# A software-pipelined attention in a hybrid decoder step: value products per pair of heads, half masks, a longer lag

## The chip, the core and the metric

The kernel runs on one core of one Trainium2 chip. The metric is the device time of one launch in microseconds (us). TensorE (PE) multiplies, VectorE (DVE), ScalarE (ACT) and GpSimd (POOL) do the elementwise work, SyncE (SP) issues weight loads. The kernel is one program with explicit semaphores; each engine works through its own list of instructions in order.

## The reference, cut to what matters

One step of a two-layer decoder trunk, for a prompt of 512 tokens and eight samples of four tokens, D_MODEL 1024, float32. Both layers hold attention that the change touches:

```python
def mem_attend(q, mem_kv):                      # 4 heads of 64, 256 memory tokens
    s = einsum('bthd,bmhd->bhtm', q, mem_kv[:, :, 0]) * (MEM_HEAD_DIM ** -0.5)
    p = softmax(s, axis=-1)
    return einsum('bhtm,bmhd->bthd', p, mem_kv[:, :, 1])

# second layer, 12 query heads over 4 KV heads (three query heads to a KV head)
o_cmp = ...   # over 31 compressed blocks, masked
o_sel = ...   # over selected blocks; with 512 tokens all causal blocks are selected
o_win = ...   # window of 512, causal
o = g[..., 0, :] * o_cmp + g[..., 1, :] * o_sel + g[..., 2, :] * o_win
```

For the prompt, the selected and the window branch are both plain causal attention over up to 512 keys, each with its own keys, values and gate.

## The kernel before, in words

The prompt's attention of a layer is cut into *pairs* ("duos" in the code): one tile of 128 queries for two heads at once, the heads e = 0 and 1 on the two halves of the partitions. The first layer has 8 pairs (2 pairs of heads x 4 query tiles, 256 memory keys). The second has 8 such pairs, then for each of two pairs of KV heads (p) the tiles i = 3, 2, 1, 0 with 128 * (i + 1) keys, for each tile the branches br = 0, 1, for each the three query heads r: 48 tile pairs. Two further pairs (`block_duo`) carry the compressed scores of a whole p in many products of 32 columns. Everything that the two stages do runs through four functions, `pe_att`, `act_att`, `dve_att` and `pool_att`, whose loops have one step k per pair:

- PE: scores of pair k into PSUM banks 2 + 2 * (k % 2) and the next (needs the exponents of k - 2); transposes of the probabilities of pair k - TURN_LAG into banks 6 and 7 (needs them normalised, and the copies of the pair before it done); then value products.
- DVE: row maximum of pair k; reciprocal of the sums of k - 1; copy of the transposed half e = 1 of pair k - TURN_LAG.
- ACT: exponent of pair k, two instructions; copy of the transposed half e = 0 of pair k - TURN_LAG; later the high part of a finished output (`hi`), whose low part DVE takes.
- POOL: normalises (and gates) the probabilities of each pair, one instruction per head.

Transposed probabilities are kept per *unit*: the three query heads of one tile and branch side by side, 384 columns for one chunk of 128 keys (512 columns for the memory heads, four tiles). When a unit's copies are there, the value products of its chunks are laid out over three steps by `att_pieces`, so some steps have none. One value product has 64 columns of weights (the values of a head) and writes 64 partitions; the two heads fill both halves of the output. It is true float32, and each such product stands as two weight loads and two matmuls in the trace. Scores in the second layer are three products in the fp32r type over high and low parts. The causal mask of the last 128 keys is added by a product of a 128 x 128 identity with the mask, one for each head:

```python
for e in range(2):
    yield ps[:, bank + e, n - P:n], ident_r, caus_r, False, True
```

During the memory pairs of the second layer ACT and DVE also prepare the high and low parts of queries and keys of p = 0 (`act_prep`, `dve_prep`, steps 0 to 4), later those of p = 1 in every second of ten steps. `before(eng, k)` at the head of each step calls these. In the first layer, `samples` puts work for the eight samples into steps 2, 3, 4 and 5.

Of the kernel before, what the change touches and what calls it, by code (L numbers as in the profile page):

```python
# [20 lines left out]
F32R = mybir.dt.float32r  # L21
# [5 lines left out]
P = 128  # L27
# [10 lines left out]
HD = 64  # L38
# [103 lines left out]
def build(nc, w, o, scratch):  # L142
    with ExitStack() as ctx:
# [53 lines left out]
        masks_r = sb("masks_r", [P, 512], F32R, at=addr["arena"] + 4 * 5120)  # L197
        q_t_lo = sb("q_t_lo", [P, KA, TOK], F32R, at=addr["arena"] + 4 * 10432)
# [1103 lines left out]
        TURN_LAG, PIECE_LAG = 2, 1  # L1302
# [11 lines left out]
        def att_totals(att):  # L1314
            n, units, outs = len(att["duos"]), len(att["units"]), len(att["outs"])
            return {"scored": n, "max_ready": n, "exp_done": 2 * n, "weight": n, "normed": 2 * n, "turned": 2 * n,
                    "pt_act": n, "pt_dve": n, "summed": units, "hi": outs, "lo": outs}

        def att_pieces(duos, units):

            pieces, pending, k, done = [], [], 0, 0
            while done < len(units) or pending:
                while done < len(units) and units[done]["last_duo"] <= k - TURN_LAG - PIECE_LAG:
                    pending.append([done, 0])
                    done += 1
                here = []
                while pending:
                    n, c = pending[0]
                    chunks = units[n]["chunks"]
                    take = chunks - c if len(pending) > 1 else min(chunks - c, -(-chunks // 3))  # L1330
                    here.append((n, c, c + take))
                    if c + take == chunks:
                        pending.pop(0)
                        units[n]["done_at"] = k
                    else:
                        pending[0][1] = c + take
                    if len(pending) <= 1:
                        break
                pieces.append(here)
                k += 1  # L1340
            return pieces
# [13 lines left out]
        def pe_att(pe, att, sm, before=no_prep):  # L1355
            duos, units, pieces = att["duos"], att["units"], att["pieces"]
            for k in range(max(len(duos) + TURN_LAG, len(pieces))):
# [19 lines left out]
                for n, c0, c1 in pieces[k] if k < len(pieces) else ():  # L1377
                    u = units[n]
                    if c0 == 0:
                        pe.wait_ge(*after(sm, "pt_act", u["last_duo"] + 1))  # L1380
                        pe.wait_ge(*after(sm, "pt_dve", u["last_duo"] + 1))
                        if u["first"] and u["out"] >= 2:
                            pe.wait_ge(*after(sm, "lo", u["out"] - 1))
                        if u["block"] is not None:
                            for out, lhsT, rhs in u["block"](u["out"] % 2):
                                nc.tensor.matmul(out, lhsT, rhs, start=True, stop=False, skip_group_check=True)
                    for c in range(c0, c1):
# [1532 lines left out]
```

## Time and profile before

| what | value |
|---|---|
| median of 3 runs | 1843.62 us (1841.39 to 1846.99) |
| the profiled execution | 1834.3 us, span 1832.5 us |
| PE busy | 1695.9 us, 93% of the span |
| DVE, ACT, POOL busy | 43%, 38%, 25% |
| mean granted clock of PE | 0.965 of full |
| first attention stage | 335.6 to 369.3 us |
| second attention stage | 1176.8 to 1361.2 us |

PE's rows are pipelined: a row lasts longer than its share of the engine, and two products on different halves of the array overlap almost wholly. The distance from start to start tells the cost; the sum of durations does not.

### The profile page before, as it was taken

How to read it: one execution, taken by the hardware profiler on the slowest of the kernel's cores; microseconds unless marked ns; L12 is line 12 of the kernel's file. 1: busy time of each engine (PE TensorE's matmuls, PEld its weight loads, DVE VectorE, ACT ScalarE, POOL GpSimd, SP SyncE). 2: the span in 40 equal slices, each digit the busy share in tenths (PEclk: the TensorE clock that was granted, in tenths of full speed). 3: DMA queues.
4: the chain of work that ended last, by engine and by line, in shares of the span. 5: the costliest groups of instructions: out<-in, count | busy, mean ns of one | idle time of the engine just before them, and what ended most of it. 6: DMA issues, size and time to landing. Idle time of an engine off the chain costs nothing.

```text
span 1832.5 us, 30792 instructions
## 1 busy us (share of the span) xinstructions
PE 1695.9 (93%) x12600; PEld 1522.6 (83%) x12600; DVE 791.9 (43%) x1295; ACT 692.3 (38%) x1327; POOL 451.0 (25%) x508
## 2 busy tenths in 40 slices
PE   2998997898999999999999899889889999999997
PEld 2787996597999999999999655555569899999996
DVE  2798325537222223245212378554544622223225
ACT  3786333325321233224223355445543532133212
POOL 0000132547110011244114101143436510011214
PEclk9999998999999999999999899789899999999998
DMA  7432521622333223322312746200012233322321
GB/s 222 161 129 82 196 91 48 207 70 61 100 92 86 76 92 92 88 74 94 106 51 82 193 197 237 53 1 1 1 47 69 70 92 93 92 72 89 92 69 50
DMA packets 149329, 174.84 MB, mean 95 GB/s; under 512 B 6300, under 2 KB 141608, under 8 KB 146504
## 3 DMA queue, kind: packets, MB, share of 16 engines
q1 hardware_dynamic: 138488, 112.19, 20.6%
q0 software_dynamic: 8656, 60.11, 9.2%
q10 hardware_dynamic: 2080, 1.05, 0.3%
q8 instruction: 76, 1.25, 0.3%
q14 instruction: 29, 0.24, 0.0%
HBM read 166.61 MB, written 15.05 MB: 99 GB/s over the span
## 4 chain that ended last, share of the span: by engine, by line
PE 80%; DVE 11%; ACT 4%; issue 2%; POOL 1%; DMA 1%; SPq 0%; DVEq 0%; ACTq 0%; POOLq 0%; PEldq 0%
PE ps L336 44%; PE ps L317 12%; PE ps L497 4%; PE ps L1009 4%; PE ps L1366 3%; PE ps L1389 2%; DVE resid L614 2%; PE ps L1375 2%; PE ps L965 2%; PE ps L2506 1%; PE ps L2458 1%; DVE w_lo L302 1%; DVE stat L1458 1%; DVE xc_lo L994 1%; DVE rstd L463 1%
## 5 line engine op out<-in xcount | busy, mean ns | idle before, releaser
L336 PE MATMUL ps<-x_hi,w_hi 128*128 128x272 f32 x1248 | 360.0, 288 | 12.2 <-DVEq L252 6.7
L336 PE MATMUL ps<-x_hi,w_lo 128*128 128x272 f32 x1248 | 359.1, 288 | 0.0
L336 PE MATMUL ps<-x_lo,w_hi 128*128 128x272 f32 x1248 | 358.4, 287 | 0.0
L302 DVE TENSOR_TENSOR w_lo<-w_raw,w_hi 128x2048 fp32r<-128x2048 f32 (+1 forms) x94 | 216.8, 2307 | 205.7 <-ACT w_hi L297 205.5
L336 PE MATMUL ps<-h_lo,w_hi 128*128 128x272 f32 x896 | 258.2, 288 | 0.0
L336 PE MATMUL ps<-h_hi,w_hi 128*128 128x272 f32 x896 | 257.8, 288 | 0.0
L336 PE MATMUL ps<-h_hi,w_lo 128*128 128x272 f32 x896 | 257.2, 287 | 0.0
L336 PEld LDWEIGHTS ps<-x_hi,w_hi 128*128 128x128 f32 x1248 | 235.1, 188 | 15.6 <-DVEq L252 9.0
L297 ACT ACTIVATE w_hi<-w_raw 128x2048 fp32r<-128x2048 f32 (+1 forms) x94 | 177.6, 1890 | 162.6 <-PE ps L336 159.2
L336 PEld LDWEIGHTS ps<-x_hi,w_lo 128*128 128x128 f32 x1248 | 235.4, 189 | 0.0
L336 PEld LDWEIGHTS ps<-x_lo,w_hi 128*128 128x128 f32 x1248 | 235.3, 189 | 0.0
L809 POOL TENSOR_TENSOR sq<-tmp 128x544 f32<-128x544 f32 x64 | 74.1, 1159 | 474.5 <-ACT tmp L743 474.3
L336 PEld LDWEIGHTS ps<-h_hi,w_hi 128*128 128x128 f32 x896 | 168.7, 188 | 0.0
L336 PEld LDWEIGHTS ps<-h_lo,w_hi 128*128 128x128 f32 x896 | 168.5, 188 | 0.0
L336 PEld LDWEIGHTS ps<-h_hi,w_lo 128*128 128x128 f32 x896 | 168.3, 188 | 0.0
L776 DVE TENSOR_TENSOR h_lo<-sq,h_hi 128x544 f32 (+1 forms) x64 | 48.0, 752 | 235.1 <-POOL sq L809 235.1
L743 ACT ACTIVATE tmp<-ps 128x544 f32<-128x544 f32 x64 | 39.9, 624 | 214.3 <-PE ps L336 214.3
L317 PE MATMUL ps<-w_hi,x_hi 128*128 128x256 f32 (+1 forms) x408 | 115.1, 282 | 1.4 <-ACT arena L2076 1.2
L985 ACT ACTIVATE xc_hi<-ps 64x256 fp32r<-64x256 f32 x256 | 97.0, 379 | 46.0 <-PE ps L965 43.4
L317 PE MATMUL ps<-w_lo,x_hi 128*128 128x256 f32 (+1 forms) x408 | 114.0, 279 | 0.0
L317 PE MATMUL ps<-w_hi,x_lo 128*128 128x256 f32 (+1 forms) x408 | 114.0, 279 | 0.0
L994 DVE TENSOR_TENSOR xc_lo<-ps,xc_hi 64x256 fp32r<-64x256 f32 x256 | 108.1, 422 | 13.1 <-ACT xc_hi L985 8.2
(408 smaller groups left out, 3266.2 us busy)
## 6 DMA issues: line engine op xcount, KB each, us to landing
w_raw<-in_w_up SPq DMA_DIRECT2D x32, 1024.0 KB, 5.4
w_raw<-in_w_down SPq DMA_DIRECT2D x32, 1024.0 KB, 5.6
out_win_s<-in_cache_win_kv SPq DMA_DIRECT2D x8, 1016.0 KB, 15.6
w_raw<-in_w_in_a SPq DMA_DIRECT2D x7, 1024.0 KB, 5.3
w_raw<-in_w_kv_shared SPq DMA_DIRECT2D x6, 1024.0 KB, 5.0
arena<-in_cache_win_kv POOLq DMA_DIRECT2D x5, 1024.0 KB, 10.5
w_raw<-in_w_mem_kv SPq DMA_DIRECT2D x4, 1024.0 KB, 5.8
w_raw<-in_w_out_a SPq DMA_DIRECT2D x4, 1024.0 KB, 5.1
```

The costliest lines, as they stand in the source:

```text
L297: nc.scalar.activation(w_hi[:, par, 0:n], w_raw[:, par, 0:n], ACT.Copy).then_inc(hi_ready, 1)
L302: nc.vector.tensor_tensor(w_lo[:, par, 0:n], w_raw[:, par, 0:n], w_hi[:, par, 0:n].bitcast(F32), ALU.subtract).then_inc(split_ready, 1)
L317: mm = nc.tensor.matmul(out, lhsT, rhs, start=n == 0, stop=n == len(terms) - 1)
L336: mm = nc.tensor.matmul(ps[:, bank + half, 0:HALF], lhsT, rhs, start=k == 0 and x == 0, stop=k == nk - 1 and x == 2)
L497: mm = nc.tensor.matmul(ps[:, bank, 0:HALF], lhsT, rhs, start=k == 0 and x == 0, stop=k == nk - 1 and x == 2)
L743: nc.scalar.activation(halves(tmp[:, n, :]), ps[:, bank:bank + 2, 0:HALF], ACT.Relu).then_inc(read_act, 1)
L776: nc.vector.tensor_tensor(h_lo[:, j, :], sq[:, n:n + 1, :], h_hi[:, j, :].bitcast(F32), ALU.subtract).then_inc(h_lo_ready, 1)
L809: nc.gpsimd.tensor_tensor(sq[:, n, :], tmp[:, n, :], tmp[:, n, :], ALU.mult).then_inc(sq_h_ready, 1)
L985: ins = nc.scalar.activation(hi, src, ACT.Copy)
L994: ins = nc.vector.tensor_tensor(lo, src, hi.bitcast(F32), ALU.subtract)
L1009: mm = nc.tensor.matmul(out, lhsT, rhs, start=j == 0 and s == 0 and x == 0, stop=j == 1 and s == 7 and x == 2, skip_group_check=True)
L1366: mm = nc.tensor.matmul(out, lhsT, rhs, start=first, stop=last, skip_group_check=True)
```

## The change

The value products are no longer made per unit but per pair: each is 128 columns wide, straight after the pair's own copies. Four things change.

- Values of pair k - 4 are multiplied in step k (VALUE_LAG = 4), so each step has value products; `att_pieces` and the units go. Transposed pairs have three places of 1024 columns each, and a copy waits until the value product three pairs earlier is done.
- TURN_LAG goes from 2 to 3: transposes and copies stand three steps behind the scores.
- ACT's copy of pair k - TURN_LAG stands ahead of the exponent of pair k.
- The mask is added in the scores' arrangement, in two halves of 64 rows: rows 0 to 63 of identity and mask over 128 columns, rows 64 to 127 over the last 64 columns, each once per head on that head's partitions. The operands (`mask_halves`) are written by four ACT copies in steps 5 and 6, in place of one in step 0.

```diff
-        TURN_LAG, PIECE_LAG = 2, 1
+        TURN_LAG, VALUE_LAG, PT_PLACES = 3, 4, 3
-        def pt_place(att, unit, e):
-            u, pitch = att["units"][unit], att["pitch"]
-            at = pitch * (2 * (unit % 2) + e)
-            return att["pt"][:, at:at + u["chunks"] * u["cols"]].rearrange("p (c x) -> p c x", x=u["cols"])
+        def pt_place(att, u, e):
+            at = 1024 * (u["nth"] % PT_PLACES) + 512 * e
+            return att["pt"][:, at:at + u["n"]].rearrange("p (c x) -> p c x", x=P)
...
+                    if u.get("halves"):
+                        pe.wait_ge(halves_ready, 4)
...
-                for n, c0, c1 in pieces[k] if k < len(pieces) else ():
-                    u = units[n]
-                    if c0 == 0:
-                        pe.wait_ge(*after(sm, "pt_act", u["last_duo"] + 1))
-                        pe.wait_ge(*after(sm, "pt_dve", u["last_duo"] + 1))
-                        if u["first"] and u["out"] >= 2:
+                v = k - VALUE_LAG
+                if 0 <= v < len(duos) and duos[v]["block"] is None:
+                    u = duos[v]
+                    pe.wait_ge(*after(sm, "pt_act", v + 1))
+                    pe.wait_ge(*after(sm, "pt_dve", v + 1))
+                    if u["first"]:
+                        if u["out"] >= 2:
                             pe.wait_ge(*after(sm, "lo", u["out"] - 1))
...
-                    for c in range(c0, c1):
+                    cols = slice(u["pos"] * P, (u["pos"] + 1) * P)
+                    chunks = u["n"] // P
+                    for c in range(chunks):
                         for e in range(2):
-                            mm = nc.tensor.matmul(ps[HD * e:HD * e + HD, u["out"] % 2, 0:u["cols"]], u["v"](c, e),
-                                                  pt_place(att, n, e)[:, c, :],
-                                                  start=u["first"] and u["block"] is None and c == 0,
-                                                  stop=u["last"] and c == u["chunks"] - 1, skip_group_check=True)
-                    if c1 == u["chunks"]:
-                        mm.then_inc(sm["summed"], 1)
+                            mm = nc.tensor.matmul(ps[HD * e:HD * e + HD, u["out"] % 2, cols], u["v"](c, e), pt_place(att, u, e)[:, c, :],
+                                                  start=u["opens"] and c == 0, stop=u["last"] and c == chunks - 1,
+                                                  skip_group_check=True)
+                    mm.then_inc(sm["summed"], 1)
...
         def act_att(act, att, sm, before):
-            for k in range(len(att["pieces"]) + 2):
+            for k in range(len(duos) + VALUE_LAG + 1):
                 before(act, k)
+                v = k - TURN_LAG
+                if 0 <= v < len(duos):
+                    att_copy(act, 0, att, sm, v)
...
-                v = k - TURN_LAG
-                if 0 <= v < len(duos):
-                    att_copy(act, 0, att, sm, v)
-                while done < len(outs) and att["units"][outs[done]["unit"]]["done_at"] < k:
+                while done < len(outs) and outs[done]["duo"] < k - VALUE_LAG:
...
-                    for e in range(2):
-                        yield ps[:, bank + e, n - P:n], ident_r, caus_r, False, True
+                    for h in range(2):
+                        for e in range(2):
+                            half = slice(HD * e, HD * e + HD)
+                            yield ps[:, bank + e, n - P + HD * h:n], halves_r[half, h, 0, :], halves_r[half, h, 1, HD * h:P], False, h == 1
...
-                nc.scalar.activation(caus_r, cst[:, C_CAUS + 384:C_CAUS + 512], ACT.Copy)
...
+            if k in (5, 6):
+                for e in range(2):
+                    h = k - 5
+                    nc.scalar.activation(halves_r[HD * e:HD * e + HD, h, :, :],
+                                         strided(cst[HD * h:HD * h + HD, C_ID:C_ID + 1], (C_CAUS + 384 - C_ID, 2), (1, P)),
+                                         ACT.Copy).then_inc(halves_ready, 1)
```

## Rows read from the trace of the kernel before

**Rows 1.** The page: the chain that ended last, by engine.
```profile
PE 80%; DVE 11%; ACT 4%; issue 2%; POOL 1%; DMA 1%; SPq 0%; DVEq 0%; ACTq 0%; POOLq 0%; PEldq 0%
```

**Rows 2.** Windows: length, busy us of PE, PEld, DVE, ACT, POOL, granted clock, DMA.
```profile
1176.80:1207.40 30.60, 24.84 (x136) 14.34 (x136) 12.90 (x29) 12.90 (x44) 11.81 (x13) 0.56 0.00 1
1207.40:1275.20 67.80, 59.51 (x408) 35.33 (x409) 38.24 (x81) 39.00 (x125) 30.57 (x48) 1.00 0.00 1
```

**Rows 3.** Waits of PE, 1207 to 1357 us: us in total, times, longest.
```profile
PE ps L1375 <- ACT walt L1406: 10.9, 13, 1.4
PE ps L1375 <- POOL lnbuf L1494: 1.9, 2, 1.3
PE ps L1375 <- POOL arena L1489: 1.5, 3, 1.1
```

**Rows 4.** Timeline of PE, steps at 128 keys: start us, us, line, tiles, count.
```profile
1265.70 0.33 PE L1366 MATMUL ps<-q_k_hi 64*128 64x128 f32 x2
1265.86 0.27 PE L1366 MATMUL ps<-k_t_lo,q_k_hi 64*128 64x128 f32 x2
1265.97 0.27 PE L1366 MATMUL ps<-q_k_hi,q_t_lo 64*128 64x128 f32 x2
1266.18 0.44 PE L1366 MATMUL ps<-masks_r 128*128 128x128 f32 x2
1266.45 0.62 PE L1375 MATMUL ps<-cst,lnbuf 128*128 128x128 f32 x4
1267.01 0.87 PE L1389 MATMUL ps<-walt,arena 128*64 128x384 f32 x4
1267.80 0.33 PE L1366 MATMUL ps<-q_k_hi 64*128 64x128 f32 x2
...
1268.56 0.62 PE L1375 MATMUL ps<-cst,lnbuf 128*128 128x128 f32 x4
1269.11 0.33 PE L1366 MATMUL ps<-q_k_hi 64*128 64x128 f32 x2
```

**Rows 5.** Timeline of PE, value products of two chunks and the scores after.
```profile
1228.60 1.51 PE L1389 MATMUL ps<-walt,arena 128*64 128x384 f32 x8
1230.04 0.44 PE L1366 MATMUL ps<-q_k_hi 64*128 64x384 f32 x2
```

**Rows 6.** Timeline of POOL in the first stage: normalising, two instructions to a pair.
```profile
348.40 1.83 POOL L1492 TENSOR_SCALAR arena<-arena,stat 128x256 f32<-128x256 f32 x2 [7.10 <-DVE stat L1471]
...
359.43 3.63 POOL L1492 TENSOR_SCALAR arena<-arena,stat 128x256 f32<-128x256 f32 x4 [0.98 <-DVE stat L1471]
```

**Rows 7.** Timeline of PE at the end of the first stage, and what follows it.
```profile
364.16 3.54 PE L1389 MATMUL ps<-lnbuf,arena 128*64 128x512 f32 x8 [0.61 <-DVE lnbuf L1408]
369.31 0.36 PE L336 MATMUL ps<-x_hi,w_hi 128*128 128x272 f32 x1 [1.62 <-DVEq L252]
```

**Rows 8.** The chain that ended last, memory pairs of the second stage: start us, us.
```profile
1186.74 0.53 ACT q_k_hi L2331
...
1189.64 0.27 ACT walt L1406
1189.91 0.53 ACT q_k_hi L2331
```

**Rows 9.** Groups by shape, 1207 to 1357 us: busy us, mean ns.
```profile
L1494 POOL TENSOR_SCALAR lnbuf<-lnbuf,stat,arena 128x512 f32<-128x512 f32 x24 | 18.3, 771 | 22.6 <-DVE stat L1471 22.6
L1423 ACT ACTIVATE lnbuf<-ps,stat 128x512 f32<-128x512 f32 x24 | 16.3, 686 | 15.8 <-DVE stat L1458 15.5
...
L1458 DVE TENSOR_REDUCE stat<-ps 128x2 f32<-128x1024 f32 x12 | 14.7, 1224 | 7.9 <-PE ps L1366 7.7
...
L1423 ACT ACTIVATE lnbuf<-ps,stat 128x128 f32<-128x128 f32 x24 | 8.6, 366 | 12.2 <-DVE stat L1458 12.2
```

**Rows 10.** Timeline of PE, last tile pair's scores and the last value product.
```profile
1350.19 0.33 PE L1366 MATMUL ps<-q_k_hi 64*128 64x128 f32 x2
...
1355.27 0.87 PE L1389 MATMUL ps<-walt,arena 128*64 128x384 f32 x4 [0.47 <-DVE walt L1408]
```

More of the change, by code:

```diff
@@ L1314, in att_totals @@
         def att_totals(att):
-            n, units, outs = len(att["duos"]), len(att["units"]), len(att["outs"])
+            n, outs = len(att["duos"]), len(att["outs"])
             return {"scored": n, "max_ready": n, "exp_done": 2 * n, "weight": n, "normed": 2 * n, "turned": 2 * n,
[L1317 to L1341, printed above, removed]
-        def pt_place(att, unit, e):
-            u, pitch = att["units"][unit], att["pitch"]
-            at = pitch * (2 * (unit % 2) + e)
-            return att["pt"][:, at:at + u["chunks"] * u["cols"]].rearrange("p (c x) -> p c x", x=u["cols"])
+                    "pt_act": n, "pt_dve": n, "summed": sum(u["block"] is None for u in att["duos"]), "hi": outs, "lo": outs}
+        def pt_place(att, u, e):
+            at = 1024 * (u["nth"] % PT_PLACES) + 512 * e
+            return att["pt"][:, at:at + u["n"]].rearrange("p (c x) -> p c x", x=P)
         def duo_banks(k, n):
@@ L1355, in pe_att @@
         def pe_att(pe, att, sm, before=no_prep):
-            duos, units, pieces = att["duos"], att["units"], att["pieces"]
-            for k in range(max(len(duos) + TURN_LAG, len(pieces))):
+            duos = att["duos"]
+            for k in range(len(duos) + VALUE_LAG):
                 before(pe, k)
@@ L1442, in dve_att @@
             duos, outs, done = att["duos"], att["outs"], 0
-            for k in range(len(att["pieces"]) + 3):
+            for k in range(len(duos) + VALUE_LAG + 2):
                 before(dve, k)
@@ L1474, in dve_att @@
                     att_copy(dve, 1, att, sm, v)
-                while done < len(outs) and att["units"][outs[done]["unit"]]["done_at"] < k - 1:
+                while done < len(outs) and outs[done]["duo"] < k - VALUE_LAG - 1:
                     x = outs[done]
@@ L2272, in tile_duo @@
                              "gate": lambda e: gm[:, i, 3 * (hd + GQ * e) + 1 + br:3 * (hd + GQ * e) + 2 + br],
-                             "unit": len(units), "pos": r, "free_at": max(len(units) - 1, 0)})
+                             "halves": p == 0 and i == TILES[0] and br == 0 and r == 0,
+                             "pos": r, "out": len(outs), "first": br == 0 and r == 0, "opens": False, "last": br == 1,
+                             "blocks": block_values(p, i),
+                             "v": lambda c, e: v_bank[:, c, br, HD * (2 * p + e):HD * (2 * p + e) + HD]})
             def block_values(p, i):
@@ L2638, in act_stage4 @@
             act_att(act, att_second, ub, act_prep)
-            act.wait_ge(*after(ub, "summed", len(att_second["units"])))
+            act.wait_ge(*after(ub, "summed", att_totals(att_second)["summed"]))
             act_split(act, W_OUTB)
```

54 lines of the change are left out of this document (26 added, 28 removed).

## Prediction

> **What bounds the kernel now.** I read the page first: TensorE (PE) carries 80% of the chain that ended last, so anything that shortens the kernel must shorten PE's own line of work or a stretch in which PE stands [rows 1]. The edit touches two attention stages only. I then cut the trace into windows around the second one (1176.8 to 1356 us; the first runs from 335.6 to 369.3 us). Its first part, the memory pairs and the first pair of compressed scores, runs at a mean granted clock of 0.56, that is mostly on the 1.2 GHz level; the first half of the tile part (1207.4 to 1275.2) at 1.00, the 2.4 GHz level, with PE busy 59.5 of 67.8 us [rows 2]. Third, the list of waits between 1207 and 1357 us: PE's transposes waited 10.9 us for ScalarE's copies of the transposed pair before, 1.9 and 1.5 us for GpSimd's normalising, 18 waits in all, 14.3 us [rows 3]. The reader should see that PE stands only at its transposes, and that the named culprit is mostly a *copy* that was queued behind an exponent.
>
> That view understates the waits. A matmul row ends late on paper (it is pipelined): a transposition that waits for nothing starts 0.27 us after the first mask product starts (1266.18 to 1266.45), while the mask rows last 0.44 us [rows 4]; each wait hides about 0.16 us in that overlap. 14.3 + 18 x 0.16 = 17.2 us, call it 17. They come after steps without a value product, where PE reaches its transposes early.
>
> **The change, part by part.** Terms are in us, for the whole kernel.
>
> *Turn three pairs back, ScalarE's copies ahead of the exponent.* A pair passes score, maximum, exponent, sum, normalising, transposition. At 512 keys that is 1.22 (maximum), 2 x 0.69 (exponents), 2 x 0.77 (normalising) [rows 9] plus some 0.5 of reciprocal and hand-overs (estimated): 4.6 us. Today it must fit into the two steps between a pair's scores and its transposition; where a step holds no value product it doesn't, and [rows 3] is the bill. After, a step at 512 keys is, estimated from the pitches below, 1.15 of scores and mask, 8 transposes and 8 value passes at 0.11, 0.2 of changes: 3.1 us; three steps less the scores leave 8 us. At 128 keys it is 0.75 + 0.25 + 0.25 + 0.2 = 1.45 us, three less the scores leave 3.6; an exponent has shrunk to 0.37 from 0.69 [rows 9], and the whole passage by the same factor to 2.5. It fits. What is late next? New is that exponent k needs the places of pair k-3, whose transposition now stands in the same step behind scores k. At 128 keys that is 0.25 us of transposes under a maximum of 0.4; at 512 it is 0.9 under 1.22. Hidden. Behind ScalarE's new first item, the copy, stands the exponent, and PE's scores k+2 wait for that: over 1 us of slack. VectorE's copies stay last in its step; the transposes two steps on no longer see them. The pair-1 preparation (five steps) makes a ScalarE-VectorE loop that may beat PE by some 0.3 us a time. So of 17 us I take **-16**, with 1 us left; bounds 0 and -17.
>
> *A value product in every step.* Sixteen tile steps have none today (2 of 3 at 128 keys, 1 of 3 at 256 and 512). From the steps at 128 keys: with a value product, transposes to next scores is 1267.80 - 1266.45 = 1.35 us, without 1269.11 - 1268.56 = 0.55 [rows 4]. The 0.80 between them hold two weight passes of 384 columns; two chunks (four passes) take 1230.04 - 1228.60 = 1.44 against 0.79 for one (1267.01 to 1267.80), so a pass is 0.325 [rows 4, 5]. 0.80 - 0.65 = 0.15 us is what entering and leaving the 64-column arrangement costs. 16 x 0.15 = **+2.4**.
>
> *Passes of 128 columns.* A third of 0.325 is 0.108 us for 128 columns. The same columns are streamed in all, but 240 passes in the tile part, and 32 for the memory pairs of the second stage, take the place of a third as many. Each now has four instructions (two loads, two products) in 0.11 us. The nearest row is score products of 128 columns: also four instructions, started 0.11 us apart (1265.86 to 1265.97) [rows 4]. I take +0.004 a pass: 240 x 0.004 = **+1**. Lower bound 0. Upper bound, if the load of the weights is not hidden at this width: the first score pair of a group, whose successor's load nothing hides, is 0.16 long and the next 0.11 [rows 4], so 0.05 a pass, 272 x 0.05 = +13.6.
> The Trainium skill (TensorE: Matmul & The Clock Gate, Part 3, "What overlaps and what doesn't") says that a weight load overlaps a running matmul only when their row groups differ; value products fill all 128 rows, so by it every pass would pay its load, and the sum would be near the +13.6 end. The 0.325 us passes here show no such load, which speaks against it at 384 columns; no row shows the form at 128.
>
> *Masks in 64-row halves.* Today score pair to mask costs a change of arrangement, 0.21 us (1265.97 to 1266.18), then two mask products and the transposes at 0.27: 0.48 from the third score pair to the transposes [rows 4]. After: two pairs of half masks in the scores' own arrangement, 0.11 each (paid by the loads, however few the columns), and the change, 0.21, then stands before the transposes, with about 0.03 for an identity that is no longer loaded ahead. 0.11 + 0.11 + 0.21 + 0.03 = 0.46. 48 x -0.02 = **-1**; it could be 0.1 a pair worse or 0.05 better: +5 to -2.5. The change moves a drain, it does not remove it. The four extra ScalarE copies at steps 5 and 6 (estimated at 0.4 us each, near an exponent of 128 columns [rows 9]) lie where ScalarE waits for PE's slow-clock scores, well ahead of the first tile pair.
>
> *Memory part of the second stage.* Its pace is not the turn lag. The preparation on ScalarE, its remainder on VectorE, the maximum behind that, the exponent, and then ScalarE's copy chase each other: 1186.74 to 1189.91 is 3.17 us a step, 0.27 of it the copy [rows 8]. Moved ahead of the exponent it runs while VectorE works, and leaves that loop, about four times; value products start earlier, at the low clock, and cost four more arrangement changes. I take **-1.5**. If denser work lifts the clock earlier, up to 4 more; if not, 0.
>
> *First stage.* Here GpSimd sets the pace: 1.82 us a pair (two rows of 0.92) [rows 6], and PE needs about 1.8. From 348.40, pairs 1 to 7 back to back end at 348.4 + 7 x 1.82 = 361.1, not 363.06 [rows 6]. Then today PE still runs both value chunks of the second head pair over 512 columns, eight rows from 364.16 for 3.54 us, to 367.7 [rows 7]. After, only the last pair's is left: copy 0.4, and two chunks at 128 columns, 0.5, so about 362.5. **-5**; bounds -6 and -2.5 (the products alone).
>
> *Tail of the second stage.* Last scores 1350.19, last value product 1355.27 + 0.87 [rows 10]. The chain after the last scores stays, but neither a copy behind an exponent nor a 384-column product ends it: **-1.3**, bounds 0 and -2.
>
> Sum: -16 + 2.4 + 1 - 1 - 1.5 - 5 - 1.3 = -21.4 us, against the profiled execution's 1834.3 (span 1832.5) that is 1813. The median of the runs shown is 1843.6, 0.5% above the profiled one; I take the difference to it: **1822**.
>
> **Rivals.** (a) *The wait moves instead of going.* Another loop (exponent k on transposes k-3, VectorE's copy last in its step, the preparation) keeps half the standing. For it: ScalarE and VectorE carry 39 and 38 us in the 67.8 us window [rows 2], over half, in strict order. Against: PE carries far more. +8: about 1831. Chance 0.14.
> (b) *Weight loads show at 128 columns.* +12.6 over my term, 1835. Against it the transposes, 128 loaded columns each for 128 streamed, four to the 0.56 of 1266.45 to 1267.01 with the change included [rows 4]. Chance 0.08.
> (c) *The other side: the two products of a pass stop running together.* Today the pair of heads shares a pass, on two halves of the columns. If at 128 columns the second waits for the first, a pass is about 0.215 and 272 passes cost 0.107 x 272 = 29 us more: 1822 + 28 = 1850, slower. It decides from about 0.19 us a pass (21.4 / 272 = 0.08 over 0.108). For it only that four instructions must go out in 0.11 us; against it the score products that do. Chance 0.04.
> (d) *The clock.* If the 128-key steps or the steps after the second compressed pair fell to 1.2 GHz for longer, up to 10 us go back (1832); if the memory part rises earlier, 4 to 6 come (1817). 0.05 and 0.12.
> (e) *Nothing to gain*: the waits are real and PE leads the chain, so the change does what it says; "same" needs (b) plus half of (a). 0.04.
>
> **How the numbers follow.** Likeliest case 0.53, its own range 1818 to 1827. Adding (a) and the better clock above and below, 1815 to 1834 leaves (b)'s upper part, (c) and (e) out, under 2 in 10. A measurement of this kernel tells about 0.3%, 5.5 us, from no change. Faster by more: all but (c), (e) and a part of (b) and (d), 0.89; within 0.3%: 0.06; slower: 0.05.
>
> **What the profile after should show.** In the tile part PE's transposes wait under 3 us in all, where 14.3 stand now. The value row becomes 128x128 columns, some 480 of them, 0.11 us apart by pairs. Mask rows become 64-row. The tile part (first tile scores to last value product) shrinks by 14 to 16 us; the first stage ends near 364 instead of 369.3. The prediction is wrong if ScalarE or VectorE waits replace PE's (a), if value passes start 0.16 or 0.21 apart (b, c), or if the clock row has new low slices.

## The result and the profile after

The changed kernel takes 1814.58 us (median of 4 runs, 1813.1 to 1822.37), the kernel before 1842.51 us (4 runs, 1835.53 to 1846.99): a ratio of 0.9848, 95% interval 0.9821 to 0.9874, so 28 us or 1.5% faster. Two repetitions gave 0.982 (0.9791 to 0.985) and 0.9823 (0.9796 to 0.9851), with medians of 1810.57 and 1811.13 us. The forecast was 1822 us, with 1815 to 1834 as its range. The direction was right; the forecast gain, some 21 us, was too small; and the median lies 0.4 us below the range, those of the repetitions 4 us.

The page of the profile after (span 1811.6 us, the execution 1813.6), the chain that ended last by engine, which answers to [rows 1]:

```profile
PE 83%; DVE 10%; ACT 3%; issue 1%; DMA 1%; POOL 1%; SPq 0%; DVEq 0%; ACTq 0%; POOLq 0%; PEldq 0%
```

TensorE (PE) leads the chain even more than before. The waits of PE in the tile part of the second stage, 1203 to 1335 us, the whole answer (us in total, times, longest), beside [rows 3]:

```profile
PE ps L1344 <- ACT lnbuf L1404: 0.3, 1, 0.3
```

18 waits with 14.3 us have become one with 0.3, and it is not one of the transposes. The windows of the second stage show the same, beside [rows 2] (length, busy us of PE, PEld, DVE, ACT, POOL, granted clock, DMA); the first is the memory part, the other two are pieces of the tile part:

```profile
1176.70:1204.40 27.70, 23.29 (x172) 14.99 (x172) 14.06 (x30) 15.09 (x49) 12.78 (x14) 0.64 0.00 1
1204.40:1263.30 58.90, 58.90 (x650) 46.97 (x648) 36.80 (x81) 40.70 (x127) 30.60 (x48) 0.99 0.01 2
1275.20:1332.40 57.20, 56.74 (x618) 44.17 (x615) 33.30 (x77) 37.60 (x126) 29.31 (x49) 1.00 0.01 2
```

PE was busy for 59.5 of 67.8 us; now for 58.90 of 58.90. The other engines carry about what they carried, in less time.

PE's timeline at 128 keys, beside [rows 4] (start us, us, line, tiles, count): the new step is 1.63 us, from 1256.28 to 1257.91. Its value products are those of the pair four back, which still has 256 keys, so there are eight rows of them.

```profile
1256.28 0.33 PE L1344 MATMUL ps<-q_k_hi 64*128 64x128 f32 x2
1256.45 0.28 PE L1344 MATMUL ps<-k_t_lo,q_k_hi 64*128 64x128 f32 x2
1256.56 0.27 PE L1344 MATMUL ps<-q_k_hi,q_t_lo 64*128 64x128 f32 x2
1256.67 0.36 PE L1344 MATMUL ps<-mask_halves 64*128 64x128 f32 x4
1256.96 0.44 PE L1353 MATMUL ps<-cst,lnbuf 128*128 128x128 f32 x2
1257.33 0.66 PE L1369 MATMUL ps<-walt,arena 128*64 128x128 f32 x8
1257.91 0.33 PE L1344 MATMUL ps<-q_k_hi 64*128 64x128 f32 x2
```

No row has idle time ahead of it. From the scores' start to the transposes it is 0.68 us here; it was 0.75 (1265.70 to 1266.45) in [rows 4]. Eight rows of value products, four passes (a pass is a pair of rows, one for each head, that run together), take 0.58 us with the change of arrangement to the scores behind them. The same at 512 keys:

```profile
1216.89 0.50 PE L1344 MATMUL ps<-q_k_hi 64*128 64x512 f32 x2
1217.23 0.39 PE L1344 MATMUL ps<-k_t_lo,q_k_hi 64*128 64x512 f32 x2
1217.46 0.40 PE L1344 MATMUL ps<-q_k_hi,q_t_lo 64*128 64x512 f32 x2
1217.69 0.31 PE L1344 MATMUL ps<-mask_halves 64*128 64x128 f32 x4
1217.93 1.09 PE L1353 MATMUL ps<-cst,lnbuf 128*128 128x128 f32 x8
1218.95 1.09 PE L1369 MATMUL ps<-walt,arena 128*64 128x128 f32 x16
1219.97 0.44 PE L1344 MATMUL ps<-q_k_hi 64*128 64x384 f32 x2
```

Sixteen rows here are eight passes; with the change they take 1219.97 - 1218.95 = 1.02 us, against 0.58 for four passes: (1.02 - 0.58) / 4 = 0.11 us a pass, no more than a third of the 384-column pass. Groups by shape in the tile part (busy us, mean ns | idle before), the first the new value products:

```profile
L1369 PE MATMUL ps<-walt,arena 128*64 128x128 f32 x480 | 37.6, 286 | 0.1
L1472 POOL TENSOR_SCALAR lnbuf<-lnbuf,stat,arena 128x512 f32<-128x512 f32 x24 | 18.3, 774 | 13.0 <-DVE stat L1449 12.9
L1404 ACT ACTIVATE lnbuf<-ps,stat 128x512 f32<-128x512 f32 x24 | 16.3, 687 | 3.1 <-DVE stat L1436 2.8
L1436 DVE TENSOR_REDUCE stat<-ps 128x2 f32<-128x1024 f32 x12 | 14.7, 1224 | 8.9 <-PE ps L1344 8.9
L1404 ACT ACTIVATE lnbuf<-ps,stat 128x128 f32<-128x128 f32 x24 | 8.6, 363 | 0.5 <-DVE stat L1436 0.5
```

The durations are those of [rows 9] to 1%; what fell is the idle time ahead of the exponent, from 15.8 to 3.1 us at 512 keys and from 12.2 to 0.5 at 128. The first stage, GpSimd (POOL) and then the end of PE's work, beside [rows 6] and [rows 7]:

```profile
351.64 12.64 POOL L1470 TENSOR_SCALAR arena<-arena,stat 128x256 f32<-128x256 f32 x14 [7.10 <-DVE stat L1449]
```

```profile
362.53 0.44 PE L1353 MATMUL ps<-cst,arena 128*128 128x128 f32 x2 [0.41 <-POOL arena L1470]
...
364.71 1.33 PE L1369 MATMUL ps<-lnbuf,arena 128*64 128x128 f32 x16
367.67 0.57 PE L337 MATMUL ps<-x_hi,w_hi 128*128 128x272 f32 x1 [1.62 <-DVEq L253]
```

GpSimd's fourteen instructions for pairs 1 to 7 now stand back to back, where they had gaps in [rows 6], and the value products behind the last pair last 1.33 us in place of 3.54. And the chain in the memory part of the second stage, beside [rows 8]: 

```profile
1178.96 1.02 ACT lnbuf L1404 x4
1179.98 0.53 ACT q_k_hi L2317
...
1181.86 1.02 ACT lnbuf L1404 x4
1182.88 0.53 ACT q_k_hi L2317
...
1195.02 4.67 PE ps L1344 x74
```

A step of this loop is 2.90 us (1178.96 to 1181.86, and 1179.98 to 1182.88); it was 3.17, and the 0.27 between them is the copy that left it. From 1188.16 on, the chain is PE's.

To compare kernels I cut each trace at PE's landmarks: "ahead" is the span's start to the first scores of the first attention stage; then the first stage; "between" up to the first scores of the second; the memory part (with the first compressed pair) up to the first scores of 512 keys; the tile part up to the start of the last value product; the gap to the next matmul; and the rest. In brackets stand the us of it in which the granted clock was on the 1.2 GHz level.

| kernel | span | ahead | first stage | between | memory part | tile part | gap | rest |
|---|---|---|---|---|---|---|---|---|
| before, the profile shown | 1832.5 | 335.6 (17) | 33.7 (7) | 807.5 | 32.0 (27) | 146.9 (13.7) | 5.5 | 471.3 |
| after | 1811.6 | 338.8 (24) | 28.8 (4) | 808.7 | 27.8 (20) | 128.5 (13.7) | 5.3 | 473.7 |

The span lost 20.9 us: 27.7 in the stretches that were edited (4.9 first stage, 4.2 memory part, 18.4 tile part, 0.2 gap), and 6.8 came back in stretches that were not (3.2 ahead, 1.2 between, 2.4 rest). The tile parts of these two have the same time at 1.2 GHz, so their 18.4 us are, but for what work fell into the slow slice, a difference of work and waits.

### The profile page after: what moved, and what is told of

Read it like the earlier page. It is cut to its first block, busy times and chain, and to the rows that moved or that the text cites. A ratio compares the mean times of both kernels' runs of the same rounds, so it can differ in the third digit from the quotient of the medians.

```text
span 1811.6 us, 31883 instructions
## 1 busy us (share of the span) xinstructions
PE 1694.0 (94%) x13112; PEld 1552.6 (86%) x13112; DVE 790.9 (44%) x1295; ACT 697.1 (38%) x1330; POOL 451.4 (25%) x508
## 3 DMA queue, kind: packets, MB, share of 16 engines
q1 hardware_dynamic: 138488, 112.19, 20.9%
## 4 chain that ended last, share of the span: by engine, by line
PE 83%; DVE 10%; ACT 3%; issue 1%; DMA 1%; POOL 1%; SPq 0%; DVEq 0%; ACTq 0%; POOLq 0%; PEldq 0%
PE ps L337 45%; PE ps L318 12%; PE ps L498 4%; PE ps L1010 4%; PE ps L1344 3%; PE ps L1369 2%; PE ps L1353 2%; DVE resid L615 2%; PE ps L966 2%; PE ps L2492 1%; PE ps L2444 1%; DVE w_lo L303 1%; DVE xc_lo L995 1%; DVE rstd L464 1%; PE ps L1517 1%
## 5 line engine op out<-in xcount | busy, mean ns | idle before, releaser
L337 PE MATMUL ps<-x_hi,w_hi 128*128 128x272 f32 x1248 | 361.6, 290 | 12.2 <-DVEq L253 6.7
L337 PEld LDWEIGHTS ps<-x_hi,w_hi 128*128 128x128 f32 x1248 | 236.9, 190 | 13.7 <-DVEq L253 7.1
```

Source lines behind the costliest of these rows:

```text
L337: mm = nc.tensor.matmul(ps[:, bank + half, 0:HALF], lhsT, rhs, start=k == 0 and x == 0, stop=k == nk - 1 and x == 2)
```

## The experiments

Two repetitions first, which also say how far profiles of one kernel differ.

**The kernel before, again (e1), and the changed kernel, again (e2, e12).** No edit.

> The kernel before, run again as its own opponent, to see how far its runs scatter and where. Theory A (the 9 us that I added between the profiled execution and the median are not part of the kernel): ratio 1.000, single runs from 1834 to 1847, and this profile shows a total anywhere in that span, the difference to the first profile lying in the half-clock stretches outside the two attention stages; the tile part again takes 147 us. Theory B (the attention stages themselves have a second, slower course, and the median run is in it): a profile near 1843 has a tile part several us longer.

> The changed kernel again. Theory A: ratio 0.985 +- 0.002, profile near 1814; the part before the first attention stage varies by up to 3 us with the clock. Theory B (the first comparison flattered it): ratio 0.988 or more, which is 22 us or less, my forecast.

> The changed kernel once more, on the chip of the three other runs, for their comparison: 1808 to 1818 us, ratio to the kernel before 0.982 to 0.987, its tile part at 128.5 us and first attention stage at 28.8 by the profile. If its profile differs from these by more than 1 us in either, the small differences between the other runs are not to be read.

Measured: before 1842.5 us (12 runs; ratio 0.9998, 0.9976 to 1.002); after 1810.57 (6 runs) and 1811.13 (5 runs). The stretches of the changed kernel came out the same to 0.1 us in the tile part (128.5, 128.5, 128.6) and in the first stage (28.8 three times); its memory part was 27.8, 27.8 and once 31.2 (26.3 us of it at 1.2 GHz, against 20.4). So a difference of 1 us in the tile part or the first stage can be read, one of 3 in the memory part can't. The ratio of e2, 0.982, is just past the 0.983 to 0.987 that its first theory gave. The kernel before, however, had a tile part of 150.4 us, not 146.9, with 25.6 us at 1.2 GHz. So the first theory of e1, that the scatter lies outside the two stages, fell, and its rival held; but of the 11.5 us between the two profiles of before, 5.7 do lie ahead of the first stage. More on that below.

**The third turn alone (e5), the copy alone (e6), the copy put back (e7).** Which part of the change took the waits away? My forecast credited "turn three pairs back" first of all.

```diff
e5, on the kernel before:
-        TURN_LAG, PIECE_LAG = 2, 1
+        TURN_LAG, PIECE_LAG = 3, 1
e6, on the kernel before (e7 is the reverse, on the changed kernel):
                 before(act, k)
+                v = k - TURN_LAG
+                if 0 <= v < len(duos):
+                    att_copy(act, 0, att, sm, v)
                 if k < len(duos):
...
-                v = k - TURN_LAG
-                if 0 <= v < len(duos):
-                    att_copy(act, 0, att, sm, v)
```

> The kernel before with the transposes and copies three pairs back, nothing else; units, 384-column value products and ScalarE's copy behind the exponent stay. Theory A (the standing was a latency that two steps could not hold): PE's waits at the transposes in the tile part fall from 14 us to under 5, the tile part is 10 to 15 us shorter, total about 1830. Rival (the copy behind the exponent is the cause, for the transposes wait for it, not for GpSimd): waits stay above 10 us, total within 3 us of before.

> The kernel before with ScalarE's copy ahead of the exponent, two pairs back as before. Theory A: the name of the wait changes from ScalarE to GpSimd, and most of it stays: 8 us or more of waits, total 3 to 6 us below before. Rival (the copy is the cause): waits under 5 us, total about 1828.

> The changed kernel with ScalarE's copy behind the exponent again, still three pairs back. Theory A: in the tile part almost nothing is lost (under 2 us), the memory part, whose loop holds the copy, is 1 us longer; total within 3 us of the changed kernel. Rival: waits of 8 us or more come back, total about 1820.

Measured: e5 1848.74 us, ratio 1.0041 (1.0019 to 1.0064), *slower* than before; e6 1829.66, 0.9934 (0.991 to 0.9959), 12 us faster; e7 1830.69, 0.995 (0.9925 to 0.9974), 20 us above the changed kernel in e2. The theory that the lag is what counts fell in all three; its rival, the place of the copy, had the waits right in all three (over 10, under 5, over 8 us). In its totals the rival was right in e6 alone: it had e5 within 3 us of before and e7 at 1820, so misplacing the copy costs more than it said. The waits of PE's transposes between 1200 and 1380 us: the largest in e5, three in e6, and the largest in e7 (the transposes' other waits, for ScalarE and GpSimd, are 2.5 us in e5 and 2.3 in e7):

```profile
PE ps L1375 <- ACT walt L1406: 14.8, 16, 1.7
```

```profile
PE ps L1375 <- POOL arena L1489: 1.8, 3, 1.3
PE ps L1375 <- POOL lnbuf L1494: 0.7, 2, 0.5
...
PE ps L1375 <- ACT walt L1406: 0.3, 1, 0.3
```

```profile
PE ps L1353 <- ACT walt L1384: 12.2, 16, 1.3
```

A third step of lag, with the copy where it was, raised the wait for the copy from 10.7 (e1) to 14.8 us. The timeline of e5 shows why (start us, us, engine, line; in brackets the idle time before and what ended it):

```profile
1249.29 0.57 ACT L1423 ACTIVATE lnbuf<-ps,stat 128x384 f32<-128x384 f32 x1
...
1249.84 0.49 ACT L1406 ACTIVATE walt<-ps 128x384 f32<-128x384 f32 x1
...
1250.47 0.85 PE L1375 MATMUL ps<-cst,lnbuf 128*128 128x128 f32 x6 [1.74 <-ACT walt L1406]
...
1251.42 0.47 ACT L1423 ACTIVATE lnbuf<-ps,stat 128x256 f32<-128x256 f32 x1 [0.71 <-PE ps L1375]
```

The exponent writes over the place of the pair three back. With a lag of three that pair's transposes stand in the same step, so the exponent waits for them (1251.42, released by L1375, after 0.71 us idle). The copy stands behind both exponents of its step (1249.84, behind 1249.29), and the transposes wait for the copy (1250.47, after 1.74 us idle). Transposes, exponents, copy, transposes: one loop per step. With the copy ahead of the exponents, the exponents are no longer between one pair's transposes and the next.

**Lag two in the changed kernel (e8).**

```diff
-        TURN_LAG, VALUE_LAG, PT_PLACES = 3, 4, 3
+        TURN_LAG, VALUE_LAG, PT_PLACES = 2, 3, 3
```

> The changed kernel with transposes two pairs back and values three. Value products stand in every step, which makes the short steps longer. Theory A: some 6 to 10 us of waits return, at 512 keys above all, where the passage takes 4.6 us and two steps less the scores hold about 5, and at 128, where they hold 2.2 against 2.5; total about 1818. Rival (with value products in every step the lag is not needed): within 2 us of the changed kernel.

Measured: 1821.1 us, 0.9898 (0.9865 to 0.9931), some 10 us above the changed kernel in e2 and e12, which excludes the rival. But the first theory expected 6 to 10 us of waits, and there are 3.3. The stretches: first stage 31.0 (+2.2), memory part 32.3 (+1.1 to +4.5), tile part 130.9 (+2.4). The waits of the transposes between 1200 and 1380 us, seven in all, at every width of keys, are all for GpSimd; the longer of their two rows:

```profile
PE ps L1353 <- POOL lnbuf L1472: 3.1, 6, 0.8
```

So once the copy stands ahead, the third turn does what the forecast said of it: it covers the passage from scores to normalised pair. How the rest of the 10 us divides, the unsteady memory part leaves open.

**Half masks alone (e3), whole masks in the changed kernel (e4).** Only the mask products and their operands.

```diff
-                    for e in range(2):
-                        yield ps[:, bank + e, n - P:n], ident_r, caus_r, False, True
+                    for h in range(2):
+                        for e in range(2):
+                            half = slice(HD * e, HD * e + HD)
+                            yield ps[:, bank + e, n - P + HD * h:n], halves_r[half, h, 0, :], halves_r[half, h, 1, HD * h:P], False, h == 1
```

> The kernel before with the half masks alone (their operands in a free place of the same buffer). Theory A, read from the changed kernel's trace: scores to transposes are 0.08 us shorter at 128 keys and 0.12 to 0.14 at 256 to 512, 48 x 0.12 = 5.6 us of PE's time; but where PE then stands waiting for its transposes the gain is lost to the wait, so 2 to 4 us here, ratio 0.998 to 0.999. Rival (my forecast): 1 us of PE's time, and ratio 1.000 whatever the waits do.

> The changed kernel with the masks of 128 rows as before. There PE never waits in the tile part, so the whole price must show. Theory A: 5 to 6 us slower than the changed kernel, about 1820, tile part 134 us against 128.5. Rival: 1 us, no difference that can be measured.

Measured: e3 1837.03, 0.997 (0.9952 to 0.9988), 5 us faster than before (somewhat more than the 2 to 4 expected, and the rival's 1.000 is outside the interval), its tile part 146.4 against the 150.4 of e1 with nearly equal low clock (24.8 and 25.6); e4 1818.35, 0.9873 (0.984 to 0.9906), 8 us above e2, its tile part 134.0 against 128.5 (17.1 and 13.7 us at 1.2 GHz), as expected. (The profiled execution of e4 is the fastest of its six and that of e2 the slowest of its six; their spans, 1812.4 and 1813.4, are not to be compared.) PE's timeline of e4 at 512 keys, beside that of the changed kernel:

```profile
1214.63 0.50 PE L1342 MATMUL ps<-q_k_hi 64*128 64x512 f32 x2
1214.97 0.39 PE L1342 MATMUL ps<-k_t_lo,q_k_hi 64*128 64x512 f32 x2
1215.20 0.40 PE L1342 MATMUL ps<-q_k_hi,q_t_lo 64*128 64x512 f32 x2
1215.53 0.44 PE L1342 MATMUL ps<-masks_r 128*128 128x128 f32 x2
1215.81 1.06 PE L1351 MATMUL ps<-cst,lnbuf 128*128 128x128 f32 x8
1216.80 1.09 PE L1367 MATMUL ps<-walt,arena 128*64 128x128 f32 x16
1217.82 0.45 PE L1342 MATMUL ps<-q_k_hi 64*128 64x384 f32 x2
```

From the third score pair to the transposes it is 0.61 us with whole masks and 0.47 with halves (1217.46 to 1217.93); the transposes then take 0.99 and 1.02 to the values. The step is 3.19 against 3.08 us: 0.11 saved, where I had priced 0.02. At 128 keys the step is 1.68 (e4) against 1.63.

**The parts added one by one (e10, e16, e11).** e10 is the kernel before with the copy ahead and half masks; e16 with the copy ahead and TURN_LAG 3; e11 with all three. What e11 lacks of the change is only the value products per pair: it keeps units and 384 columns. The edits are those above.

> The kernel before with two parts of the change: ScalarE's copy ahead of the exponent, and masks in 64-row halves; turns two back, value products three back and in 384-column units as before. Theory A (the parts add: the copy alone was worth 12.8 us, the halves alone 5 us): 1842 - 18 = 1824 us, tile part from 140.0 to about 134.5. Rival B (behind the copy the transposes wait for the exponent, so that earlier scores only make them wait longer): 1829, and the waits of TensorE between 1200 and 1380 rise from 2.8 us to 6 or more.

> The kernel before with two parts of the change: ScalarE's copy ahead of the exponent, and transposes three pairs back with values collected into units as before; whole masks. Theory A (the third turn pays 8 to 16 us once the copy stands ahead): 1815 to 1822, tile part 131 to 134. Rival B (the third turn only pays with the half masks, which bring the scores and so the exponent earlier): 1827 to 1832, tile part near the 140.0 of the copy alone.

> The run before this one with a third part: transposes three pairs back and value products four back, still collected into units of 384 columns. Only the value products of 128 columns per pair are left out of the whole change. Theory A (the value products per pair are worth little, some 2 to 4 us, and the lag some 8 to 10): 1813 to 1817 us, and the landmarks of the tile part at 129 to 131. Rival B (lag 3 pays only where value products stand in every step, to cover the transposes' wait): 1822 to 1826, no better than without the lag, and the wait of the transposes for ScalarE or for GpSimd is seen again. Rival C (the 384-column products are the cheaper ones, so that this is faster than the whole change): below 1810.

| kernel | median us, ratio | first stage | memory part | tile part |
|---|---|---|---|---|
| before (e1) | 1842.5, 0.9998 | 33.7 | 31.9 | 150.4 (25.6) |
| copy (e6) | 1829.7, 0.9934 | 33.7 | 31.4 | 140.0 (17.1) |
| copy, halves (e10) | 1830.8, 0.9935 (0.9908 to 0.9961) | 33.8 | 31.8 | 135.5 (17.5) |
| copy, lag 3 (e16) | 1821.2, 0.987 (0.9818 to 0.9923) | 30.1 | 32.0 | 132.6 (13.7) |
| copy, halves, lag 3 (e11) | 1814.8, 0.9835 (0.9802 to 0.9868) | 30.1 | 32.7 | 126.0 (6.8) |
| the whole change (e12) | 1811.1, 0.9823 (0.9796 to 0.9851) | 28.8 | 31.2 | 128.6 (14.6) |

The totals of e11 and e16, and the tile part of e16, came out as their first theory expected; the tile part of e11, 126.0, is 3 us below its 129 to 131. The third turn is worth 7 us in the tile part with whole masks and 9.5 with halves, in both with less low clock, and 3.6 in the first stage. e10 is not clear: its tile part fell by 4.5 us, near the 5.5 expected, but its median stayed with the copy alone, which is its rival's number. The rival's reason, waits of 6 us or more, did not come: the transposes waited 4.2 us, against 2.8 in e6. The execution of e10 that was profiled (span 1824.4) is the fastest of its five, and e6 and e10 ran on different occasions, with intervals 9 us wide; e3, e4 and e2, which shared one, show the halves in their medians. The last part, values per pair, brought 1.3 us in the first stage and nothing that the medians can tell (the intervals of e11 and e12 overlap almost wholly). Its tile part is 2.6 us *longer*, with 7.8 us more at 1.2 GHz. If PE did half the work in those, they cost 3.9 us, and the work itself would be 1.3 us less; at the rate of the two profiles of before (3.5 us longer for 11.9 more at 1.2 GHz) they cost 2.3, and the work would be 0.3 more. So I read no loss and no gain there. PE's transposes in e11 waited 0.7 us in all for ScalarE's copies.

**Is the distance from profile to median in the edited stretches (e13, e14, e15)?** The kernel before, three more profiles.

> The kernel before, looked at again for its profile. Theory A (the tile part of before usually holds some 20 to 27 us of low clock, and the first profile with 13.7 was a lucky one): of three profiles (this and the next two) at least two have 20 us or more there and a tile part of 149 to 151 us. Rival B (the distance lies outside the edited stages): the tile part stays at 146.5 to 147.5 in at least two of three, and the stretch ahead of the first attention stage is above 338 us where the span is above 1838.

> As the run before this one: the kernel before, a further profile; the two theories and their numbers are the same.

> As the two runs before this one: the kernel before, a further profile; the two theories and their numbers are the same.

| kernel before | span | ahead | tile part | gap | rest |
|---|---|---|---|---|---|
| the profile shown | 1832.5 | 335.6 | 146.9 (13.7) | 5.5 | 471.3 |
| e1 | 1844.0 | 341.3 | 150.4 (25.6) | 5.9 | 473.3 |
| e13 | 1843.8 | 337.5 | 150.5 (25.6) | 5.9 | 473.6 |
| e14 | 1838.1 | 335.7 | 150.5 (25.5) | 5.9 | 472.8 |
| e15 | 1837.0 | 334.8 | 150.5 (25.5) | 5.9 | 472.8 |

The first theory held in all three: with e1, four later profiles have a tile part of 150.4 or 150.5 us with 25.5 us at the lower level, and the first was the odd one out. The low clock stands in two places. In the middle it is one slice of 13.7 us in the first profile (1279.1 to 1292.8) and of 20.5 us in e14 (1279.2 to 1299.7), both at a granted 0.50; and in the later profiles a second slice begins ahead of the end of the tile part (at 1354.3 in e14), 5 us of which still belong to it, where in the first it begins behind (1357.6). The 6.8 us more in the middle, at half the clock, would by themselves make 3.4 of the 3.5 us (an estimate). It need not be a matter of one chip: single runs as fast as the first profile, 1834.13 and 1834.31 us with the same mean clock of 0.965, stand among the runs of before beside e5 and beside e13, on two chips. The window in the middle, 1275 to 1310 us, in the profile shown of before, in e14, and in the changed kernel (columns as in the windows above):

```profile
1275.00:1310.00 35.00, 32.22 (x223) 20.71 (x224) 18.35 (x35) 15.30 (x46) 12.23 (x19) 0.80 0.01 1
```

```profile
1275.00:1310.00 35.00, 33.15 (x208) 20.85 (x207) 16.86 (x32) 14.78 (x44) 11.83 (x18) 0.71 0.00 1
```

```profile
1275.00:1310.00 35.00, 34.70 (x378) 28.19 (x374) 22.04 (x41) 24.13 (x70) 18.32 (x28) 1.00 0.01 2
```

The granted clock of the window is 0.80 in the lucky execution, 0.71 in the usual one, and 1.00 in the changed kernel, in which this window is already other work: it reaches its slice in the middle earlier (1261.5 in the profile shown), the slice is 13.7 us long instead of 20.5, and the next begins only behind the tile part. Over the kernels the low clock of the tile part mostly falls as PE's waits there do: 40.0 us in e5, 25.6 before, 17.1 with the copy ahead, 13.7 with the lag as well, 6.8 in e11. The order isn't strict (e7 waits 14.5 us and has 15.6; e4 waits for nothing and has 17.1), so what sets the slice's length stays open.

**A cheaper normalising in the first stage (e9).** With the first stage still led by GpSimd, one edit to its instruction for pairs without a gate: a second scalar, a column of ones.

```diff
-                        ins = nc.gpsimd.tensor_scalar(pr, pr, one, None, ALU.mult)
+                        ins = nc.gpsimd.tensor_scalar(pr, pr, one, ones[:, 0:1], ALU.mult, ALU.mult)
```

> The changed kernel with one edit: the normalising of a memory pair on GpSimd, which has one scalar (the block's reciprocals) and takes 925 ns for 128x256, is written with two scalars, the second a column of ones, as the gated form is, which takes 558 ns on the same shape. Theory A (the form of the instruction costs, not its shape, and the GpSimd chain sets the first attention stage): the rows of this line fall from about 925 to about 560 ns; the first stage of 28.8 us, in which 14 such instructions stand back to back for 12.64 us, loses 2 to 3 us, the memory part of stage 2 (27.8 us) about 0.5, and the ratio to the kernel before falls from that of the changed kernel by 0.001 to 0.002. Rival B (the gated form is cheaper because of its operands, such as where they lie): the rows stay near 925 ns and nothing moves. Rival C (the rows fall, but the first stage is then held by the exponents and copies of ScalarE): the rows are at 560 ns and the stage loses under 1 us.

Groups of GpSimd by shape (busy us, mean ns), in the changed kernel and in e9:

```profile
L1470 POOL TENSOR_SCALAR arena<-arena,stat 128x256 f32<-128x256 f32 x16 | 14.5, 930 | 10.5 <-DVE stat L1449 10.5
...
L1472 POOL TENSOR_SCALAR lnbuf<-lnbuf,stat,arena 128x256 f32<-128x256 f32 x24 | 13.2, 559 | 13.1 <-DVE stat L1449 13.0
```

```profile
L1470 POOL TENSOR_SCALAR arena<-arena,stat,cst 128x256 f32<-128x256 f32 x16 | 8.7, 553 | 14.3 <-DVE stat L1449 14.1
```

The form is what costs: 930 ns fell to 553 for the same 256 columns. The first stage went from 28.8 to 27.2 us, 1.6 less where I expected 2 to 3, and the memory part of the second stage stayed at 27.8, where I expected 0.5. Fourteen times 0.38 us would be 5.3, so GpSimd no longer leads. PE does: in e9 the chain that ended last is PE's without a break from 349.21 us to the end of the stage's value products, 0.63 of scores, 0.59 of transposes and 0.59 of values to a pair, 1.81 us, as much as GpSimd's two instructions took in the changed kernel (1.81 from 362.48). ScalarE, the third theory's guess, is not on it. The median is 1812.13 us, 0.9828 (0.98 to 0.9855), against 0.9823 for the changed kernel beside it: faster than before, not measurably faster than the change.

## Why the forecast was right or wrong, step by step

**The sum, and the steps that failed.** I summed -21.4 us against one profiled execution, which gives 1813, and then added "the difference to the median", 9 us, as if all of it lay where the change does not reach. That step failed, and with it one term, the half masks. The four further profiles of before have a mean span of 1840.7, the three of the changed kernel one of 1813.6, so 27.1 us less. The edited stretches alone account for 30.4 (4.9 first stage, 3.0 memory part, 21.9 tile part, 0.6 gap); 3.4 came back elsewhere (2.5 ahead, 1.1 between, -0.2 in the rest). Against my 21.4 the edited stretches thus gave 9.0 more:

- 4.0 are low clock in the tile part and the gap (3.6 and 0.4). They are half of the 8 us between the first profile's span and that mean, and they sat, as 12 us more at 1.2 GHz, in the very stretch that the change shortened. My sum had no term for them.
- About 3 are the half masks, -4 where I had -1.
- 1.5 are the memory part, which also rests on the clock (below).
- The rest, under 1 us, I can't assign.

The match of 1813 with the execution of 1813.6 is partly luck: against the first profile the edited stretches gave 27.7, not 21.4, and 6.8 came back in stretches with nothing edited.

**Waits removed, -16 us.** Right in size, wrong in its reason. 14.3 us of waits became 0.3. The tile part fell by 18.4 at equal clock; my terms for it (-16 + 2.4 + 1 - 1 - 1.3) gave 14.9, and the mask term below accounts for 3 of the 3.5 missing. But I read from [rows 3] that the culprit was "a copy queued behind an exponent" and still worked the gain out from the lag: time for the passage against steps available. The lag alone made the kernel 7 us slower (e5); the copy's place, one moved statement, made it 12 faster (e6), and the lag then another 8 to 16 (e16 against e6, e11 against e10). I had even written down that exponent k needs the places of pair k-3, "hidden" under the maximum. It is hidden only because the copy moved; alone it closes the loop of e5.

**Half masks, -1.** Mis-sized; it is -4 to -5, beyond the end -2.5 of my bounds. From the third score pair to the transposes I had 0.11, 0.11 and 0.21, and 0.03 for an identity not loaded ahead: 0.46. At 128 keys it is 0.40 (1256.56 to 1256.96), of which the half masks and the change of arrangement behind them take 0.29 (1256.67 to 1256.96) where I had 0.35. At 512 keys those take 0.24 (1217.69 to 1217.93): behind a third pair of 512 columns the halves come cheaper, while I had priced them at 128 keys and "paid by the loads" for all 48 steps. Against whole masks (e4) a step is 0.11 us shorter at 512 keys and 0.05 at 128, with the 0.03 behind the transposes paid in both; a mean of some 0.08 or 0.09, by 48, is the 4. The tile parts agree: 4.0 us from e1 to e3, and 5.5 from e2 to e4, with 3.4 us more at 1.2 GHz in e4.

**A value product in every step, +2.4, and 128-column passes, +1.** The prices hold in the rows, the sum is not shown. Passes are 0.11 us apart, and with 0.58 - 4 x 0.11 = 0.14 the change of arrangement costs what I had read. Rivals (b), weight loads that show, and (c), products that stop running together, are both out. The Trainium skill (TensorE: Matmul & The Clock Gate, Part 3, "What overlaps and what doesn't") says that a weight load overlaps a running matmul only when their row groups differ. The trace does not agree: these products fill all 128 rows, and 0.11 us a pass leaves no room for the 0.05 of a load that I had priced in (b). Whether the stretch paid the 3.4 us can't be told: from e11 to e12 the tile part rose by 2.6 us, and what is left of that at equal clock is between 0.3 more and 1.3 less.

**Memory part, -1.5.** The copy's 0.27 us left the loop of four steps as described (3.17 to 2.90). The stretch gave 4.2 in two profiles and 0.7 in the third (31.2, with 26.3 us at 1.2 GHz), so the better-clock branch of rival (d) came, in part of the executions. e4 and e9, which keep the copy's place, the lags and the values per pair, also have 27.9 and 27.8 with 20.3 us at 1.2 GHz. Neither lag 3 with units (32.7) nor values per pair with lag 2 (32.3) came down to it; its cause stays open.

**First stage, -5.** It gave 4.9. Its end "near 364" was wrong only since the stage began 3.2 us later, with 7 us more at 1.2 GHz ahead of it. GpSimd led it as forecast. By the parts, 3.6 come with the lag (e16: 30.1 against 33.7) and 1.3 with the values per pair.

**Tail, -1.3.** It held. From the last scores to the end of the last value product it was 1355.27 + 0.87 - 1350.19 = 5.95 us in [rows 10]; now it is 1331.87 + 0.98 - 1328.26 = 4.59:

```profile
1328.26 0.33 PE L1344 MATMUL ps<-q_k_hi 64*128 64x128 f32 x2
...
1331.87 0.98 PE L1369 MATMUL ps<-walt,arena 128*64 128x128 f32 x8
```

**Rival (a)**, the wait that moves, did not come in the whole change, but it is just what e5 and e7 are: it needed only the copy left in its place. I had priced it at +8. In the changed kernel (e7) it costs 20 of the 32 us gained in e2, and with the lag alone (e5) all of the gain and 7 us more.

## What to carry to other kernels

When a list of waits names an engine, ask which instruction stands ahead of the named one in that engine's queue, and try that order before adding lag: here one moved statement was worth 12 us, and a deeper lag without it cost 7. Before a sum is set against a median, profile the kernel several times and put the scatter to its stretches; what lies in a stretch that the change makes denser goes with it. Price a small matmul at each width of its neighbours: the half masks cost 0.29 us with the change behind them after 128 columns and 0.24 after 512.

## What the runs showed of the hardware that I had not expected

- GpSimd's tensor_scalar with one scalar takes 930 ns for 128x256, with two scalars 553: without the second operation the same work takes 68% longer (e9).
- The same kernel in the same place gets a low-clock slice of 13.7 us in one execution and of 20.5 in four others; its tile part, with the end of it, then holds 13.7 or 25.5 us of low clock and differs by 3.6 us.
- 128-column products with 64-column weights on all 128 rows follow each other at 0.11 us a pair, a third of what 384 columns take (0.325): at this width too their weight loads add no time that can be seen.
